# Dilated attention with another item order, a ring of six pairs of turned probabilities, and new slots

**Trace summary.** One profiled execution on the slowest core, in us unless ns is written; L12 is line 12 of the kernel. 1 busy time (PEld: TensorE's weight loads), 2 busy tenths in 40 slices (PEclk: granted clock), 3 DMA queues, 4 the chain that ended last, 5 costly groups with the idle time before them and its releaser, 6 DMA issues.

```text
span 2099.1 us, 33697 instructions
## 1 busy us (share of the span) xinstructions
PE 1917.0 (91%) x14454; PEld 1390.5 (66%) x14454; DVE 1000.8 (48%) x1382; ACT 644.8 (31%) x1004; POOL 217.1 (10%) x218
## 2 busy tenths in 40 slices
PE   6878999899997899989999779989899999999993
PEld 5757999889996899855765669874344444444440
DVE  4664554555654677756545774663122121111116
ACT  4334333544444533330033531422111111111110
POOL 0000000000000100002100014401111121121213
PEclk9878999999999999999899879989999999999996
DMA  9313555544442777546511000066998998998886
GB/s 328 101 61 114 190 188 180 168 152 153 150 151 91 263 248 250 162 150 193 160 51 43 0 13 4 3 274 269 386 381 341 379 382 347 379 371 353 329 344 256
DMA packets 191893, 438.68 MB, mean 209 GB/s; under 512 B 24208, under 2 KB 145552, under 8 KB 162448
## 3 DMA queue, kind: packets, MB, share of 16 engines
q1 hardware_dynamic: 156336, 352.02, 45.6%
q0 software_dynamic: 23040, 43.05, 6.0%
q10 hardware_dynamic: 12384, 41.69, 5.1%
HBM read 501.68 MB, written 26.21 MB: 251 GB/s over the span
## 4 chain that ended last, share of the span: by engine, by line
PE 79%; DVE 10%; DMA 4%; ACT 3%; issue 2%; SPq 0%; POOL 0%; ACTq 0%; DVEq 0%; POOLq 0%
PE psum L344 30%; PE psum L3324 15%; PE psum L3345 7%; PE psum L1538 7%; PE psum L3295 4%; PE psum L1545 2%; DMA mem<-in_exp_w_dram 2%; PE psum L2555 2%; ACT w_hi L400 1%; DMA mem<-in_na_w_qkv_dram 1%; PE psum L2539 1%; DVE w_lo L405 1%; DVE mem L3449 1%; PE psum L564 1%; PE psum L3085 1%
## 5 line engine op out<-in xcount | busy, mean ns | idle before, releaser
L405 DVE TENSOR_TENSOR w_lo<-mem,w_hi 128x2048 fp32r<-128x2048 f32 x122 | 279.3, 2291 | 264.6 <-ACT w_hi L400 262.0
L344 PE MATMUL psum<-x_hi,w_hi 128*128 128x256 f32 x1216 | 352.0, 289 | 4.5 <-DVE x_lo L551 4.5
L3324 PE MATMUL psum<-mem 128*64 128x512 f32 x1536 | 342.4, 599 | 9.5 <-DMA mem<-in_exp_w_dram 9.4
L344 PE MATMUL psum<-x_hi,w_lo 128*128 128x256 f32 x1216 | 346.1, 285 | 0.0
L344 PE MATMUL psum<-x_lo,w_hi 128*128 128x256 f32 x1216 | 345.3, 284 | 0.0
L400 ACT ACTIVATE w_hi<-mem 128x2048 fp32r<-128x2048 f32 x122 | 233.8, 1918 | 199.7 <-PE psum L344 186.1
L3324 PEld LDWEIGHTS psum<-mem 128*64 128x64 f32 x1536 | 110.6, 138 | 233.2 <-issue 214.6
L344 PEld LDWEIGHTS psum<-x_hi,w_hi 128*128 128x128 f32 x1216 | 235.8, 194 | 11.1 <-DVE w_lo L405 4.9
L344 PEld LDWEIGHTS psum<-x_lo,w_hi 128*128 128x128 f32 x1216 | 239.3, 197 | 0.7
L344 PEld LDWEIGHTS psum<-x_hi,w_lo 128*128 128x128 f32 x1216 | 238.1, 196 | 0.0
L3345 PE MATMUL psum<-mem 128*64 128x512 f32 x768 | 177.0, 603 | 1.2 <-DVE mem L3396 1.0
(11 more groups left out here) (494 smaller groups left out, 2963.4 us busy)
## 6 DMA issues: line engine op xcount, KB each, us to landing
mem<-in_exp_w_dram SPq DMA_DIRECT2D x192, 1024.0 KB, 12.5
mem<-in_dil_w_qkv_dram SPq DMA_DIRECT2D x36, 1024.0 KB, 5.3
mem<-in_ada_w_dram POOLq DMA_DIRECT2D x48, 512.0 KB, 4.7
y_rows<-mem ACTq DMA_DIRECT2D x48, 512.0 KB, 8.0
mem<-in_ffn_w_gate_dram SPq DMA_DIRECT2D x22, 1024.0 KB, 5.6
mem<-in_ffn_w_up_dram SPq DMA_DIRECT2D x22, 1024.0 KB, 5.6
mem<-in_ffn_w_down_dram SPq DMA_DIRECT2D x22, 1024.0 KB, 4.8
mem<-in_w_in_dram SPq DMA_DIRECT2D x13, 1024.0 KB, 5.6
```

Of the source, the lines that this page charges most:

```text
L344: ins = pe.matmul(out, lhs[a], rhs[b], start=start and k == 0, stop=stop and k == 2, **kw)
L405: dve.tensor_tensor(w_lo[n % SLOTS][:, 0, :], ring[:, n % SLOTS, :], w_hi_f[n % HI][:, 0, :], ALU.subtract).then_inc(S("w_split"), 1)
L3324: ins = pe.matmul(psum[r, up, :].rearrange("p (a n) -> p a n", a=2), xg[:, b % 2, c, x * P + 64 * e:x * P + 64 * e + 64], w_up[s][e][:, :, ...
```

**Starting point.**

| what | value |
|---|---|
| median of three runs | 2100.27 us |
| lowest, highest | 2098.11, 2106.24 us |
| span of the profiled execution | 2099.1 us |
| TensorE matmuls busy | 1917.0 us (91%) |
| VectorE busy | 1000.8 us (48%) |
| ScalarE busy | 644.8 us (31%) |

**Computes.**

```python
def dilated_attention(x, w_qkv, w_o):          # x: (1, 256, 1024), 16 heads of 64, three groups
    b, s, _ = x.shape
    qkv = (x @ w_qkv).reshape(b, s, N_GROUPS, 3, N_HEADS, HEAD_DIM)
    slopes = alibi_slopes(N_HEADS)
    outs, lses = [], []
    for g, (window, dil) in enumerate(DIL_GROUPS):     # (128, 1), (512, 4), (2048, 16)
        ...
        q, k, v = (to_sub(qkv[:, :, g, i]) for i in range(3))
        o, lse = banded_attention(q * HEAD_DIM ** -0.5, k, v, radius, slopes * dil)
        ...
    alpha = jax.nn.softmax(jnp.stack(lses, axis=0), axis=0)
    o = jnp.einsum('gbsh,gbshd->bshd', alpha, jnp.stack(outs, axis=0).astype(jnp.float32)).astype(x.dtype)
    return o.reshape(b, s, D_MODEL) @ w_o
```

**Change tried.** The items of the last two blocks of heads come in another order: queries and keys of block 2, queries and keys of block 3, values of block 2, values of block 3. An item's number is looked up in a table. The turned probabilities get six buffers for pairs in place of one. The starts of pairs 9 to 15 are 51, 54, 57, 60, 63, 66 and 69. The product with the values has its own list of slots: 18, 21, 26, 30, 35, 39, 44, 48, 66, 67, 68, 69, 72, 72, 73 and 74, stands ahead of the transposes in a slot, and the loop ends with slot 74. Waits follow the new order.

```diff
--- before.py
+++ after.py
@@ -791,7 +791,8 @@
     dil_v = [alloc(GROUPS, NT, SEQ) for _ in range(2)]
     dil_s = alloc(2, DIL_W)
     dil_p = alloc(2, DIL_W)
-    dil_pT = alloc(2, DIL_W)
+    DIL_RING = 6
+    dil_pT = alloc(DIL_RING, 2, DIL_W)
     dil_max = alloc(2 * HEADS)
     dil_sum = alloc(2 * HEADS)
     dil_inv = alloc(2 * HEADS)
@@ -977,13 +978,16 @@
                     bias(m // 3)
 
 
-    DIL_ITEMS = [(hb, g, kind) for hb in range(4) for kinds in ((0, 1), (2,)) for g in range(GROUPS) for kind in kinds]
-    START = [18 * (q // 4) + 12 + ((0, 4, 9, 13) if q < 12 else (0, 4, 7, 10))[q % 4] for q in range(PAIRS2)]
-    SLOTS2 = range(START[-1] + 7)
+    DIL_ITEMS = [(hb, g, kind) for hb, kinds in ((0, (0, 1)), (0, (2,)), (1, (0, 1)), (1, (2,)), (2, (0, 1)), (3, (0, 1)),
+                                                 (2, (2,)), (3, (2,))) for g in range(GROUPS) for kind in kinds]
+    DIL_AT = {item: n for n, item in enumerate(DIL_ITEMS)}
+    START = [12, 16, 21, 25, 30, 34, 39, 43, 48, 51, 54, 57, 60, 63, 66, 69]
+    VALUES = [max(s + 5, 2 * DIL_AT[q // 4, GROUPS - 1, 2] + 2 + q % 4) for q, s in enumerate(START[:12])] + [72, 72, 73, 74]
+    SLOTS2 = range(VALUES[-1] + 1)
 
     def dil_item(hb, g, kind):
 
-        return 9 * hb + (2 * g + kind if kind < 2 else 6 + g)
+        return DIL_AT[hb, g, kind]
 
     def dil_pe(pe):
 
@@ -1032,20 +1036,22 @@
                                         qt[r, g, hp, own], kt[r, g, hp, own], start=True, stop=True)
             ins.then_inc(S("dil_scores"), 1)
 
-        def turn(q, x):
+        def turn(q, x, read):
             u = 2 * q + x
             pe.wait_ge(*at("dil_scaled", u + 1))
             if q:
                 pe.wait_ge(*at("dil_pT", u - 1))
-                if x:
-                    pe.wait_ge(*at("dil_o", q))
+            if x and read:
+                pe.wait_ge(*at("dil_o", read))
             for j in range(3):
                 ins = pe.transpose(bank(4 + x, P, j * P), dil_p[:, x, j * P:(j + 1) * P], ident)
             ins.then_inc(S("dil_turned"), 1)
 
-        def values(q):
+        def values(q, turns):
             hb, hp, t = heads2(q)
-            pe.wait_ge(*at("dil_pT", 2 * q + 2))
+            pe.wait_ge(*at("dil_pT", turns))
+            if q:
+                pe.wait_ge(*at("dil_o", q))
             moved(pe, 12 + dil_item(hb, GROUPS - 1, 2))
             v = dil_v[hb % 2]
             for j in range(4):
@@ -1053,10 +1059,10 @@
                     e = slice(2 * HD * hp + HD * x, 2 * HD * hp + HD * x + HD)
                     if j < 2:
                         cols_, lhs = slice(0, P), v[:, 0, j, e]
-                        rhs = dil_pT[:, x, j * P:(j + 1) * P]
+                        rhs = dil_pT[:, q % DIL_RING, x, j * P:(j + 1) * P]
                     else:
                         cols_, lhs = slice(HD * (j - 2), HD * (j - 1)), v[:, j - 1, t, e]
-                        rhs = dil_pT[:, x, SEQ + HD * (j - 2):SEQ + HD * (j - 1)]
+                        rhs = dil_pT[:, q % DIL_RING, x, SEQ + HD * (j - 2):SEQ + HD * (j - 1)]
                     ins = pe.matmul(psum[HD * x:HD * x + HD, 5, DIL_W + cols_.start:DIL_W + cols_.stop], lhs, rhs,
                                     start=j == 0, stop=j >= 2, skip_group_check=True)
             ins.then_inc(S("dil_pv"), 1)
@@ -1071,12 +1077,13 @@
                 if half == 1:
                     ins.then_inc(S("item_used"), 1)
             for q in range(PAIRS2):
+                if s == VALUES[q]:
+                    values(q, sum(s > a + 3 for a in START) + sum(s > a + 4 for a in START))
+            for q in range(PAIRS2):
                 if s == START[q] + 3:
-                    turn(q, 0)
+                    turn(q, 0, 0)
                 elif s == START[q] + 4:
-                    turn(q, 1)
-                elif s == START[q] + 6:
-                    values(q)
+                    turn(q, 1, sum(v <= s for v in VALUES))
                 elif s == START[q]:
                     scores(q)
 
@@ -1113,9 +1120,9 @@
 
         def turned(q, x):
             act.wait_ge(*at("dil_turned", 2 * q + x + 1))
-            if q:
-                act.wait_ge(*at("dil_pv", q))
-            act.activation(dil_pT[:, x, :], bank(4 + x, DIL_W), ACT.Copy).then_inc(S("dil_pT"), 1)
+            if q >= DIL_RING:
+                act.wait_ge(*at("dil_pv", q - DIL_RING + 1))
+            act.activation(dil_pT[:, q % DIL_RING, x, :], bank(4 + x, DIL_W), ACT.Copy).then_inc(S("dil_pT"), 1)
 
         for s in SLOTS2:
             n, half = divmod(s, 2)
@@ -1123,6 +1130,12 @@
                 for dst, src, f in dil_move(act, n):
                     ins = act.activation(dst, src, ACT.Copy, scale=f)
                 ins.then_inc(S("qkv_moved0"), 1)
+            for q in range(PAIRS2):
+                if s == VALUES[q]:
+                    hb, hp, t = heads2(q)
+                    act.wait_ge(*at("dil_pv", q + 1))
+                    act.activation(by_residue(oT[:, 2 * hb + hp, :])[:, 2 * t:2 * t + 2],
+                                   bank(5, P, DIL_W).rearrange("p (r i) -> p r i", r=2), ACT.Copy).then_inc(S("dil_o"), 1)
             for q in range(PAIRS2):
                 if s == START[q] + 1:
                     exp(q, 0)
@@ -1131,11 +1144,6 @@
                     turned(q, 0)
                 elif s == START[q] + 4:
                     turned(q, 1)
-                elif s == START[q] + 6:
-                    hb, hp, t = heads2(q)
-                    act.wait_ge(*at("dil_pv", q + 1))
-                    act.activation(by_residue(oT[:, 2 * hb + hp, :])[:, 2 * t:2 * t + 2],
-                                   bank(5, P, DIL_W).rearrange("p (r i) -> p r i", r=2), ACT.Copy).then_inc(S("dil_o"), 1)
             if half == 1 and n < len(DIL_ITEMS):
                 hi_act(act, DIL_QKV + n + HI)
```

**Effect.** Change in run time: -0.4%.

The changed kernel took 2095.04 us (median of six runs, 2094.39 to 2096.96), the kernel before 2100.61 us in the runs beside it: a ratio of 0.996, 95% interval 0.9946 to 0.9974. The profiled execution spans 2095.1 us, against 2099.1 us before.

A forecast was written before the change was run, and what follows sets the result against it. TensorE, in order and nearly always busy during projection products, was taken as the bound, with a 21.7 us tail of nearly lone softmax rounds. Tail -9.8, moved work +3.4 to 4.5, waits +1, clock -1: net about -6.5, 2094 us, range 2086 to 2101.

The forecast's parts named there:

- The tail falls from 21.7 to 11.9 us: Between last projection product and output projection: remaining moves, values groups, transposes, copies and end sum to 11.9 us, 9.8 us shorter.
- Moved work costs 3.4 to 4.5 us in the stream: In the stream of products, where TensorE has no free time: two pairs' scores and four transposes add 3.4 to 4.5 us.
- About 1 us of short waits at even starts: At starts on an item's first half, the weight split precedes the scaling: three short waits, 1 us together.
- About 1 us back from the clock: Behind the shorter tail: less time at low clock may return about 1 us.
- The ring and the later values relieve next to nothing: Ahead of the tail: six buffers and later values slots relieve waits that hardly exist; no size given.
- The strongest way to the other side: At three slots a pair VectorE and ScalarE fall behind, eight late transposes wait 2 us each; kernel about 2108 us.

**Why the prediction was right.**

The main cause of the measured 5.6 us: the scores of all of the last four pairs start while projection products still run (before, two of the four had to wait for their end), so the stretch from the last product to the output projection, in which nearly nothing but the softmax of the last pairs went on, fell from 21.70 to 12.11 us. Of these 9.59 us, 3.98 were given back in the stretch of products. With all else of the change kept and the old starts put back, along with the values slots of the last four pairs that hang on them, the stage took 304.3 us again (303.9 before the change, 297.8 with it; the changed kernel and the one with the old starts repeated to 0.1 us in a second trace). About 2 us of that 304.3 are a low clock in the tail (mean 0.57, against 0.86 before the change), so I put the earlier starts alone at 4.5 us, an estimate, and some 1.5 us to the new order and the other values slots.

- *The tail falls from 21.7 to 11.9 us.* Measured 12.11. (The 11.98 us of busy TensorE in 23.50 us, from which the forecast set out, take in 1.8 us of products; the tail itself had 10.22 us in 21.70.) The terms held: the move 1.46 us, values groups 0.89, transposes 0.52 and 0.55, handovers to ScalarE's copies, and the end from the last values group to the projection 4.55 us, to the hundredth as before.
- *Moved work costs 3.4 to 4.5 us in the stream.* The attention's own busy time there grew by 3.97 us. What I had not foreseen is that the products themselves took 1.34 us less with the same 1728 matmuls. In the chain of waits a half item of products takes 3.02 us directly behind scores or values, and 2.83 us elsewhere; the new slots seem to leave fewer such seams. The slots bear this out in part: work of these two kinds stands behind 26 half items before and behind 22 after, since some values now share a slot with scores. At 0.19 us each that is 0.8 of the 1.34 us, an estimate; the rest is open. The saving does not come from the earlier starts: with the old starts put back and the new order and values slots kept, the products took 1.54 us less than before.
- *About 1 us of short waits at even starts, because the weight split on VectorE stands before the scaling.* Idle time of TensorE in the stretch rose by 1.35 us. The cause was right: with the scaling alone put ahead of the split, idle time fell from 6.21 to 0.62 us and the kernel took 2091.3 us. (The kernel before, run beside it, took 2104.08 us.) But I had charged these waits to the dense starts alone, and three of 1 us together was too little: in the last two blocks of heads they took 2.59 us, against 1.45 us before, and the first of them (0.89 us) is there with the old starts too. Two more (2.32 and 0.67 us) stood unchanged in the first blocks before the change. And the change added one of another kind, 0.58 us for ScalarE's copy of a finished output.
- *About 1 us back from the clock.* Only 0.43 us came in the output projection. The term was over-sized: even the shorter tail ends with 3.66 us of idle TensorE, and the first 2.9 us of the projection's products ran at 0.50 in both kernels. What the clock gave back inside the tail (mean 0.98 against 0.86) is part of the 9.59 us.
- *The ring and the later values relieve next to nothing.* With the ring alone on the kernel before, the stage took 303.78 us against 303.86. With the order and the later values too, but the old starts, idle time in the stretch of products was 4.81 us against 4.86. No wait was relieved, as said; what this step left out is the time of the products, above.
- *The strongest way to the other side: VectorE and ScalarE fall behind at three slots a pair, and the kernel takes 2108 us.* (Its own terms, eight waits of 2 us in place of the 1 us, give 2109 to 2110.) It did not happen; with the scaling moved the same dense starts leave 0.62 us of idle time in 249 us.

Net in the stage: -9.59 + 3.97 - 1.34 + 1.35 - 0.43 = -6.04 us, where the forecast had -6.5; the kernel ended at 2095.04 us where 2094 was forecast. Part of this closeness is luck. The forecast's own terms (-9.8, +3.4 to 4.5, +1, -1) add up to -5.3 to -6.4 and not to -6.5. The 1.34 us that the products saved, which no term had, made good what the clock, the waits and the tail fell short of their terms. And the whole time scatters behind the stage by as much as the change is worth: measured again, the change took 2096.25 us and the kernel before 2103.91 us, 7.7 us apart and not 5.6. The Trainium skill, in the page Perfetto Trace Analysis, section Optimization Strategy, advises to look for the gaps of the engine one optimizes for, see which semaphore ended them, and let that dependency start sooner. This case's traces agree twice over: it is what the change does with the 21.70 us behind the last product, and what the moved scaling did with the 6.21 us between the products.

One step of my reasoning in the experiments did fail. I expected that putting the last pair alone back behind the products would cost 3 us of tail, since its softmax would run beside the values groups of its neighbours. It cost 4.66 us: the neighbours' values were done by the time its scores were, TensorE waited 2.84 us in one piece, and behind that wait it ran at the low clock (its last values group took 1.55 us instead of 0.89).

**What to carry to other kernels.**

Where attention is woven into a stream of products, look at what stands behind the last product first: rounds of scores, softmax, transposes and values are only free while something else feeds TensorE, and bringing forward the inputs of the last rounds (here keys and queries before values) is worth the hidden rounds less the TensorE work that moves into the stream. Then read the short waits in the stream for their order: an in-order engine that does a long, patient task (the weight split) ahead of a short, urgent one (the scaling) makes the busiest engine wait although it has time for both. A buffer ring is the price of such a reordering; here it gained nothing by itself (303.78 against 303.86 us).

**What the runs showed of the hardware.**

The clock within a tail of this kind can stretch it by microseconds, and the waits of the tail do not by themselves tell which clock it gets. Before the change TensorE was granted 1.00 (2.4 GHz) through a wait of 2.72 us, then 0.54, nearly all of it at the lower level of 1.2 GHz, then 1.00 again; three stretches of the kernel before:

```profile
643.30:646.90 3.60, 0.89 (x16) 0.78 (x16) 2.75 (x4) 1.18 (x2) 0.00 (x0) 1.00 0.90 283
646.90:650.60 3.70, 3.52 (x26) 2.02 (x26) 1.34 (x5) 0.54 (x2) 0.00 (x0) 0.54 0.02 4
652.40:656.90 4.50, 2.94 (x42) 2.00 (x42) 3.26 (x9) 2.77 (x8) 0.00 (x0) 1.00 0.00 0
```

With the old starts under the new item order the same tail stayed low for 15 us. The row and the two lines below it are from the first trace of that kernel, and the second has the same durations:

```profile
646.50:661.60 15.10, 13.27 (x106) 9.14 (x106) 6.83 (x18) 6.39 (x17) 0.00 (x0) 0.50 0.00 1
```

```profile
646.50 0.90 PE L1047 MATMUL psum<-mem 128*128 128x128 f32 x3 [2.57 <-DVE mem L1169]
...
650.61 1.55 PE L1066 MATMUL psum<-mem 128*64 128x128 f32 x16 [0.58 <-ACT mem L1125]
```

There a values group took 1.55 us instead of 0.89. Yet the waits ahead of it were like those of the kernel before: 1.65 and 2.57 us against 1.65 and 2.72, and then 0.58 us in both. Why the one tail came back to the high clock and the other stayed low is not shown. The Trainium skill (TensorE: Matmul & The Clock Gate, section What's actually happening) names two states of the clock, 1.2 and 2.4 GHz. The rows agree, in that a stretch that lies in one state shows 0.50 or 1.00. The Trainium skill, on the same page, TensorE: Matmul & The Clock Gate, in its Part 4: PE-mode transpose, says that the high clock does not engage for transposes. Here the three transposes of a head took 0.55 us in the stretch with 1.00 (at 652.52 us) and 0.90 us in the one with 0.54:

```profile
646.99 0.90 PE L1043 MATMUL psum<-mem 128*128 128x128 f32 x3 [2.72 <-DVE mem L1161]
```

So for transposes among other matmuls the measurement decides, and it shows them at the high clock. Whether a stream of transposes alone would get it, no run here shows.

The whole times spread by 20 us (the kernel before: 2095.83 to 2116.18) while the stage repeated to 0.1 us. In part the spread is again the clock, far behind the change. One 20 us stretch of the second block, of the kernel before and then of the one with the ring alone, whose stages are equal to 0.1 us:

```profile
1320.00:1340.00 20.00, 17.93 (x408) 14.87 (x403) 12.98 (x39) 16.61 (x35) 13.26 (x6) 1.00 0.02 4
```

```profile
1320.00:1340.00 20.00, 18.87 (x314) 16.43 (x314) 10.17 (x30) 12.82 (x29) 10.09 (x5) 0.65 0.01 2
```

At 1.00 TensorE does 408 matmuls in it, at 0.65 only 314, and the next transposes for a norm start 6.0 us later in the second trace (1390.19 against 1384.20 us). Over the eight traces of this case the way from the stage to these transposes takes either 690 to 691 us (five traces) or 696 to 697 us (three). In two of the three long ones (the ring alone, and the first trace with the old starts) the clock is 0.86 over its last 90 to 97 us, where the kernel before has 0.96; in the third, the one with the last pair put back, it is 0.96 there too, and its 6 us lie elsewhere. What tips it one way or the other stays open.
